# Second attention of a two-layer decoder: table, keys and outputs in pieces, and the diagonal of maxima moved to ScalarE

## The diff under test

- The bias table's high part (`hk_hi`, ScalarE) and low part (`hk_lo`, GpSimd) are made in eight pieces of one pair each, one a pair, where it was one activation and two subtractions.
- The keys' high and low parts are made for each of the two key heads by itself; the first is done before the first query, the second after it (its low part during pair 0).
- The diagonal of maxima is made by ScalarE, eight activations of 128 x 128 a pair, in place of two VectorE products of 128 x 512.
- ScalarE does the next pair's queries (`swa_hi`) before the two sinks and not behind them; the outputs' parts (`out_hi`, `out_lo`) are made one chunk a pair from pair 2 on.
- GpSimd subtracts three of the weight units by halves, one half a pair.
- TensorE takes more steps of the output projection beside pairs 6 and 7, and fewer behind pair 7. In the first attention the sums of the first pair come two steps earlier (k == 2, was 4).

```diff
@@ -440,19 +442,32 @@
                 low(2 * i + 1, 1)
 
             low(U_Q + 1, (U_Q + 1) % 2)
-            pool.wait_ge(hankel_hi_ready, 1)
-            for half in range(2):
-                heads = slice(half * HEADS // 2, (half + 1) * HEADS // 2)
+
+            def hankel_low(j):
+                pool.wait_ge(hankel_hi_ready, j + 1)
+                heads = slice(2 * j, 2 * j + 2)
                 nc.gpsimd.tensor_tensor(hk_lo[:, heads, :], hank[:, heads, :], hk_hi[:, heads, :].bitcast(F32),
                                         ALU.subtract).then_inc(hankel_lo_ready, 1)
+
+            def low_half(u, half):
                 if half == 0:
+                    pool.wait_ge(w_hi_ready, u + 1)
+                for q in (2 * half, 2 * half + 1):
+                    c = slice(q * UNIT // 4, (q + 1) * UNIT // 4)
+                    ins = nc.gpsimd.tensor_tensor(w_lo[:, u % 2, c], stage[:, u % 2, c], w_hi[:, u % 2, c].bitcast(F32),
+                                                  ALU.subtract)
+                if half == 1:
+                    ins.then_inc(w_lo_ready, 1)
+
+            hankel_low(0)
+            for j in range(PAIRS - 1):
+                hankel_low(j + 1)
+                if j < PAIRS - 2:
+                    low_squares(swa_sq_lo, swa_sq_hi, 0, swa_squared, j + 4, swa_squares_split)
+                if j == 0:
                     low(U_Q + 2, (U_Q + 2) % 2)
-
-            for j in range(PAIRS - 2):
-                low_squares(swa_sq_lo, swa_sq_hi, 0, swa_squared, j + 4, swa_squares_split)
-                if j % 2 == 1:
-                    u = U_Q + 3 + j // 2
-                    low(u, u % 2)
+                else:
+                    low_half(U_Q + 3 + (j - 1) // 2, (j - 1) % 2)
             u = U_Q + PAIRS // 2 + 2
             low(u, u % 2)
             assert (u + 1) % 2 == 0
@@ -762,37 +777,59 @@
                 u = U_Q + v
                 split(u // 2 + SLOT, u, u % 2)
 
+            def hankel_hi(j):
+                heads = slice(2 * j, 2 * j + 2)
+                nc.scalar.activation(hk_hi[:, heads, :], hank[:, heads, :], ACT.Copy).then_inc(hankel_hi_ready, 1)
+
+            def key_hi(g):
+                act.wait_ge(swa_normed, 1)
+                for half in range(2):
+                    ins = nc.scalar.activation(kd_hi[64 * half:64 * half + 64, g, :], qkn[64 * g:64 * g + 64, 1, :],
+                                               ACT.Copy)
+                ins.then_inc(key_hi_ready, 1)
+
             swa_square(0, qkn[:, 1, :])
             split_q(1)
             swa_rstd(0)
             act.wait_ge(hank_landed, 16)
-            nc.scalar.activation(hk_hi[:], hank[:], ACT.Copy).then_inc(hankel_hi_ready, 1)
+            hankel_hi(0)
             swa_square(1, q_raw[:, 0, :])
-            act.wait_ge(swa_normed, 1)
-            for g in range(2):
-                for half in range(2):
-                    ins = nc.scalar.activation(kd_hi[64 * half:64 * half + 64, g, :], qkn[64 * g:64 * g + 64, 1, :],
-                                               ACT.Copy)
-            ins.then_inc(swa_hi_ready, 1)
             swa_rstd(1)
+            key_hi(0)
             swa_hi(0)
+            key_hi(1)
             swa_square(2, q_raw[:, 1, :])
-            split_q(2)
+
+            def swa_diags(j):
+                for e in range(2):
+                    act.wait_ge(swa_max_ready, 2 * j + e + 1)
+                    after(act, swa_sinks_done, 2 * j - 1 + e)
+                    for qb in range(TB):
+                        ins = nc.scalar.activation(swa_diag[:, e, qb * P:(qb + 1) * P], ident, ACT.Identity,
+                                                   scale=nm[:, e, qb:qb + 1])
+                    ins.then_inc(swa_diag_ready, 1)
+
             for j in range(PAIRS - 1):
+                hankel_hi(j + 1)
+                if j >= 2:
+                    out_hi(1, swa_out_stored, j - 2)
+                swa_diags(j)
                 swa_rstd(j + 2)
-                if j == 5:
-
-                    for c in range(4):
-                        out_hi(1, swa_out_stored, c)
-                swa_probs(j)
+                for kb in range(TB):
+                    swa_exp(j, kb)
                 swa_hi(j + 1)
+                for e in range(2):
+                    swa_sink(j, e)
+                if j == PAIRS - 2:
+                    out_hi(1, swa_out_stored, 5)
                 if j + 2 < PAIRS:
                     swa_square(j + 3, q_raw[:, j % 2, :])
                 swa_rec(j)
-                if j % 2 == 1:
+                if j == 0:
+                    split_q(2)
+                elif j % 2 == 1:
                     split_q(3 + j // 2)
-            for c in range(4, 6):
-                out_hi(1, swa_out_stored, c)
+            swa_diags(PAIRS - 1)
             swa_probs(7)
             out_hi(1, swa_out_stored, 6)
             swa_rec(7)
@@ -1117,7 +1154,7 @@
                                        op0=ALU.mult, op1=ALU.mult).then_inc(swa_normed, 1)
 
             def swa_lo(i):
-                dve.wait_ge(swa_hi_ready, i + 2)
+                dve.wait_ge(swa_hi_ready, i + 1)
                 after(dve, swa_scores_done, TB * i)
                 for e in range(2):
                     own, other = slice(64 * e, 64 * e + 64), slice(64 - 64 * e, 128 - 64 * e)
@@ -1130,24 +1167,26 @@
                 h_lo(FILL_Q, c)
             V.tensor_tensor(v_t[:], ps[:, 2, :], rst[:, 0, :], ALU.mult).then_inc(v_t_ready, 1)
             V.memset(swa_vx[:, :, :, HD:2 * HD], 1.0)
-            swa_norm(0, qkn[:, 1, :], qkn[:, 1, :], 3)
-            swa_query_raw(0)
-            swa_norm(1, q_raw[:, 0, :], qkn[:, 0, :], 2)
-            swa_query_raw(1)
-            dve.wait_ge(swa_hi_ready, 1)
-            for g in range(2):
+
+            def key_lo(g):
+                dve.wait_ge(key_hi_ready, g + 1)
                 for half in range(2):
                     ins = V.tensor_tensor(kd_lo[64 * half:64 * half + 64, g, :], qkn[64 * g:64 * g + 64, 1, :],
                                           kd_hi[64 * g:64 * g + 64, g, :].bitcast(F32), ALU.subtract)
-            ins.then_inc(swa_lo_ready, 1)
-            swa_lo(0)
-
+                ins.then_inc(key_lo_ready, 1)
+
+            swa_norm(0, qkn[:, 1, :], qkn[:, 1, :], 3)
+            swa_query_raw(0)
             dve.wait_ge(v_turned, 1)
             for g in range(2):
                 src = ps[:, 7, :].rearrange("p (b n) -> p b n", b=TB)[:, :, HD * g:HD * g + HD]
                 for half in range(2):
                     ins = V.tensor_scalar(swa_vx[:, g, :, 2 * HD * half:2 * HD * half + HD], src, -0.5, None, ALU.mult)
             ins.then_inc(swa_v_ready, 1)
+            swa_norm(1, q_raw[:, 0, :], qkn[:, 0, :], 2)
+            key_lo(0)
+            swa_query_raw(1)
+            swa_lo(0)
 
             def swa_max(j):
                 for e in range(2):
@@ -1162,14 +1201,11 @@
                     dve.wait_ge(swa_max_found, 2 * j + e + 1)
                     V.tensor_scalar(nm[:, e, :], nm[:, e, :], nsink[:, bass.ds(2 * j + e, 1)], None,
                                     ALU.min).then_inc(swa_max_ready, 1)
-                    dve.wait_ge(swa_max_ready, 2 * j + e + 1)
-                    after(dve, swa_sinks_done, 2 * j - 1 + e)
-                    V.tensor_tensor(swa_diag[:, e, :].rearrange("p (b n) -> p b n", b=TB),
-                                    ident[:, None, :].to_broadcast([P, TB, P]),
-                                    nm[:, e, :, None].to_broadcast([P, TB, P]), ALU.mult).then_inc(swa_diag_ready, 1)
 
             def swa_den(j):
 
+                if j == 0:
+                    dve.wait_ge(key_lo_ready, 2)
                 for e in range(2):
                     dve.wait_ge(swa_out_done, 2 * j + e + 1)
                     dve.wait_ge(swa_sinks_ready, 2 * j + e + 1)
@@ -1187,18 +1223,19 @@
                 swa_max(j)
                 if j:
                     swa_out(j - 1)
+                if j >= 2:
+                    out_lo(1, FILL_OUT_B, j - 2)
                 swa_norm(j + 2, q_raw[:, (j + 1) % 2, :], qkn[:, 0, :], 2)
                 if j + 2 < PAIRS:
                     swa_query_raw(j + 2)
-                if j == 5:
-                    for c in range(4):
-                        out_lo(1, FILL_OUT_B, c)
+                if j == 0:
+                    key_lo(1)
                 swa_lo(j + 1)
                 swa_den(j)
+            out_lo(1, FILL_OUT_B, 5)
             swa_max(7)
             swa_out(6)
-            for c in range(4, 7):
-                out_lo(1, FILL_OUT_B, c)
+            out_lo(1, FILL_OUT_B, 6)
             swa_den(7)
             swa_out(7)
             out_lo(1, FILL_OUT_B, KC - 1)
@@ -1298,7 +1335,7 @@
                 wh = w_hi[:, s, :].rearrange("p (t k n) -> p t k n", t=2, k=KC)
                 wl = w_lo[:, s, :].rearrange("p (t k n) -> p t k n", t=2, k=KC)
                 for k in range(KC):
-                    if k == 4 and sum_before is not None:
```

(19 more changed lines are left out.)

## The computation

```python
def _swa_sink_attention(h, w_q, g_q, k_band, v_band, sinks, rel_bias, w_out):
    q = _rmsnorm((h @ w_q).reshape(bsz, seq, SWA_Q_HEADS, HEAD_DIM), g_q)
    qb = q.reshape(bsz, nblk, WINDOW, SWA_KV_HEADS, SWA_GROUP, HEAD_DIM)
    s = jnp.einsum('bnqkgd,bnjkd->bnkgqj', qb, k_band) * (HEAD_DIM ** -0.5)
    s = s + bias[None, None]                       # bias = rel_bias[bucket(distance)]
    s = jnp.where(mask[None, :, None, None], s, -jnp.inf)
    p = jax.nn.softmax(jnp.concatenate([s, sink], axis=-1), axis=-1)[..., :-1]
    o = jnp.einsum('bnkgqj,bnjkd->bnqkgd', p, v_band)
    return o.reshape(bsz, seq, SWA_Q_HEADS * HEAD_DIM) @ w_out
```

## Baseline

| | us |
|---|---|
| median of 3 runs | 1234.91 (1232.08 to 1237.37) |
| profiled execution, its own time | 1231.83 |
| its span in the trace | 1230.0 |
| TensorE matmuls busy | 1185.0 (96%) |
| VectorE / ScalarE / GpSimd busy | 576.5 / 480.2 / 559.3 |
| mean granted TensorE clock | 0.991 |

### One profiled run, no edit

The page is one execution under the profiler, slowest core; times in us unless marked ns, Lnnn a source line. Parts: engine busy times, 40 slices in busy tenths (PEclk is TensorE's granted clock), DMA queues, the critical chain, the costliest instruction groups (busy, mean ns, idle before and its releaser), DMA issues.

```text
span 1230.0 us, 15042 instructions
## 1 busy us (share of the span) xinstructions
PE 1185.0 (96%) x5634; PEld 985.2 (80%) x5634; DVE 576.5 (47%) x717; ACT 480.2 (39%) x594; POOL 559.3 (45%) x383
## 2 busy tenths in 40 slices
PE   6999999989999999999999799989999999999998
PEld 6887888877888888888888588877888888888887
DVE  5857878866633100234223778986643200233100
ACT  5348778854322211122224555653422111222121
POOL 4512533524566544565445602224565544555542
PEclk9999999989999999999999899999999999999999
DMA  6221121122233344223332201112233322333331
GB/s 223 84 69 35 35 68 34 34 69 69 69 103 102 103 135 138 79 92 103 103 102 74 97 1 35 35 35 57 80 103 102 103 84 87 103 102 102 98 109 34
DMA packets 142236, 101.20 MB, mean 82 GB/s; under 512 B 3128, under 2 KB 141552, under 8 KB 142192
## 3 DMA queue, kind: packets, MB, share of 16 engines
q1 hardware_dynamic: 142128, 100.56, 27.7%
q10 hardware_dynamic: 64, 0.03, 0.0%
HBM read 98.47 MB, written 2.12 MB: 82 GB/s over the span
## 4 chain that ended last, share of the span: by engine, by line
PE 67%; issue 15%; DVE 8%; POOL 6%; ACT 3%; DMA 1%; SPq 0%; POOLq 0%; ACTq 0%; DVEq 0%
PE ps L1221 21%; PE ps L1222 21%; PE ps L1223 21%; POOL w_lo L412 5%; POOL fox_sq_lo L419 1%; DVE xn_lo L864 1%; DVE rst L836 1%; DVE swa_diag L1167 1%; DVE x_hat L857 1%; ACT w_hi L471 1%; DMA x_in<-in_x 1%; ACT q_hl L733 0%; DVE q_hl L1124 0%; DVE sqt L840 0%; PE ps L1543 0%
## 5 line engine op out<-in xcount | busy, mean ns | idle before, releaser
L412 POOL TENSOR_TENSOR w_lo<-stage,w_hi 128x512 fp32r<-128x512 f32 x356 | 520.5, 1492 | 476.8 <-ACT w_hi L471 470.1
L471 ACT ACTIVATE w_hi<-stage 128x2048 fp32r<-128x2048 f32 x88 | 168.4, 1914 | 476.3 <-PE ps L1223 471.4
L1221 PE MATMUL ps<-xn_hi,w_hi 128*128 128x512 f32 x720 | 285.8, 397 | 0.4 <-issue 0.3
L1222 PE MATMUL ps<-xn_lo,w_hi 128*128 128x512 f32 x720 | 280.9, 390 | 0.0
L1223 PE MATMUL ps<-xn_hi,w_lo 128*128 128x512 f32 x720 | 280.8, 390 | 0.0
L1221 PE MATMUL ps<-r_hi,w_hi 128*128 128x512 f32 x512 | 199.8, 390 | 0.0
L1223 PE MATMUL ps<-r_hi,w_lo 128*128 128x512 f32 x512 | 199.3, 389 | 0.0
L1222 PE MATMUL ps<-r_lo,w_hi 128*128 128x512 f32 x512 | 199.2, 389 | 0.0
L1221 PEld LDWEIGHTS ps<-xn_hi,w_hi 128*128 128x128 f32 x720 | 135.7, 188 | 31.3 <-issue 3.1
L1222 PEld LDWEIGHTS ps<-xn_lo,w_hi 128*128 128x128 f32 x720 | 135.6, 188 | 29.1 <-issue 1.9
L1223 PEld LDWEIGHTS ps<-xn_hi,w_lo 128*128 128x128 f32 x720 | 135.5, 188 | 28.6
(11 more groups left out here) (207 smaller groups left out, 1623.9 us busy)
## 6 DMA issues: line engine op xcount, KB each, us to landing
stage<-in_w_up SPq DMA_DIRECT2D x32, 1024.0 KB, 5.4
stage<-in_w_down SPq DMA_DIRECT2D x32, 1024.0 KB, 5.5
stage<-in_w_in_a SPq DMA_DIRECT2D x16, 512.0 KB, 5.1
stage<-in_w_in_a SPq DMA_DIRECT2D x4, 1024.0 KB, 6.3
stage<-in_w_out_a SPq DMA_DIRECT2D x4, 1024.0 KB, 5.0
stage<-in_w_q_b SPq DMA_DIRECT2D x4, 1024.0 KB, 5.0
stage<-in_w_out_b SPq DMA_DIRECT2D x4, 1024.0 KB, 5.0
x_in<-in_x SPq DMA_DIRECT2D x4, 512.0 KB, 7.5
```

The lines of the kernel that those rows point to most:

```text
L412: ins = nc.gpsimd.tensor_tensor(w_lo[:, s, c], stage[:, s, c], w_hi[:, s, c].bitcast(F32), ALU.subtract)
L471: nc.scalar.activation(w_hi[:, s, :], stage[:, s, :], ACT.Copy).then_inc(w_hi_ready, 1)
L1221: mm(out_, st_hi, mv_hi, start=start, stop=False)
L1222: mm(out_, st_hi, mv_lo, start=False, stop=False)
```

## Forecast, written ahead of the run

TensorE was taken to bound the second attention's stretch, though not full there. The terms 3.5 + 4 + 4 + 2.5 - 1.5 = 12.5 us off 1234.9 us gave about 1222 us, range 1214 to 1230.

## Timing with the edit

The kernel now needs 1.4% less time.

The changed kernel took 1216.44 us, median of 4 runs (1214.69 to 1220.01), against 1234.89 us for the kernel before on the same chip (4 runs): a ratio of 0.9859, 95% interval 0.9843 to 0.9875, or 18.4 us by medians. The span of the profiled execution went from 1230.0 to 1213.2 us, 16.8 us.

The account below looks back on a forecast made before the run.

Parts of the forecast that it names:

- wait ahead of the first rough scores: Start of second attention: an eighth of the table and half the keys ahead of the first query save 3.5 of 4.5 us.
- waits for the queries of pairs 1 to 7: Second attention's pairs: converting the next query ahead of the sinks removes some 4 of the other 6.1 us of query waits.
- waits for the diagonal: Second attention: taking the diagonal of maxima off VectorE removes some 4 of the 5.9 us the biased scores wait.
- low clock in the second attention: TensorE around 700 to 710 and 810 to 820 us: shorter gaps give back perhaps 2.5 of 3.4 us.
- waiting that comes back behind the last pair: Behind the last pair: fewer output pieces are left there, so some 1 to 1.5 us of waiting returns.
- the two terms of the pairs: Second attention: query waits (some 4 of 6.1 us) and diagonal waits (some 4 of 5.9 us) taken away.
- ScalarE's added work: Eight 128 x 128 activations a pair, about 0.3 us each, 2.5 us a pair; in most pairs the next projection covers them.
- the way to a slower kernel that was named: ScalarE finishes diagonals about 2 us behind the projection in every pair, costing 16 us, some 1238 us; chance of slower 0.06.

## Review

### Why the prediction was right in its direction and short by 6 us

The forecast was 1222 us, range 1214 to 1230; the kernel took 1216.4 us against 1234.9.

**Main cause.** TensorE limits the second attention, and before the change it was kept waiting there, mostly for the queries of the next pair of heads. Of the 16.8 us by which the span fell, 8.7 came from the start of that stage and 7.7 from its pairs up to pair 6; 2.3 came from the first attention, and from pair 6 on the stage lost 1.8.

In the pairs two things held the queries back. On ScalarE the two sinks of a pair's softmax (1.26 us) stood ahead of the queries' high part; on VectorE the diagonal of maxima, 0.69 us alone and 1.74 us beside GpSimd's weight subtraction, stood ahead of the outputs and the next queries' norm. In the kernel before, GpSimd subtracted weights beside every second pair, as here in pair 2:

```profile
738.33 5.93 POOL L412 TENSOR_TENSOR w_lo<-stage,w_hi 128x512 fp32r<-128x512 f32 x4 [3.50 <-ACT w_hi L471]
...
739.68 1.73 DVE L1167 TENSOR_TENSOR swa_diag<-kept,nm 128x512 fp32r<-128x512 f32 x1
```

Pairs 2 and 4, with such a diagonal, took 17.5 us, and pairs 1, 3 and 5 took 16.25. The change removes both causes: a pair takes 15.4 us. With only the sinks ahead of the queries again the kernel took 1223.9 us, with only the diagonal on VectorE again 1228.6 us, with both 1230.3 us. The single losses, 7.5 and 12.1 us, do not add, since in a pair the later of the two counts. With the diagonal on VectorE the span grew by 11.6 us: 6.9 in the pairs and 4.3 around pair 6, where a wait for an output part grew from 4.2 to 8.0 us.

The terms of the forecast, in us saved, beside what the traces show for each:

| term | forecast | by the traces |
|---|---|---|
| wait ahead of the first rough scores | 3.5 | 3.6 |
| waits for the queries of pairs 1 to 7 | 4 | 8.3 |
| waits for the diagonal | 4 | 5.9 |
| low clock in the second attention | 2.5 | 2.0 |
| waiting that comes back behind the last pair | -1.5 | -1.3 |
| earlier sums in the first attention | none | 2.3 |
| new wait for an output part in pair 6 | none | -4.2 |
| sum | 12.5 | 16.6 |

So the step that was mis-sized is the two terms of the pairs, 8 us for 14.2. That the two terms left out, 2.3 and -4.2 us, nearly cancel is luck.

**The start of the stage: the size was right, most of the reason wrong.** The prediction took 3.5 of the 4.5 us ahead of the first rough scores (from which the maxima are taken) away, because fewer of the keys and of the bias table come ahead of the first query on ScalarE. The wait went from 4.47 to 0.89 us. With all four key copies ahead again but the table still in pieces it was 4.52 us, and the kernel took 1220.0 us. So the keys were the reason and the table's 3.61 us on ScalarE were not: before, the square of the first query came right behind the table, but it still had to wait 0.27 us for that query's raw values from VectorE, and it began 7.30 us behind the stage's first sum of squares both before and after the change. And only some 1.3 of the 3.6 us come from the keys' high parts on ScalarE. The other 2.3 lie on VectorE, which with all the keys ahead made four of their low parts, 3.85 us, ahead of the first query's, and with the change makes two, 1.37 us.

The other 5.1 us of the start are a wait that is gone and the clock. Before, TensorE waited for the first pair's diagonal:

```profile
709.04 0.47 PE L1561 MATMUL ps<-q_hl,kd_hi 128*128 128x512 f32 x1 [2.55 <-DVE swa_diag L1167]
```

That diagonal of 0.69 us took 4.95 us, from 701.82 to 706.77 us, beside a subtraction of the table on GpSimd of 4.58 us that ended at 706.22 us. With GpSimd's table pieces at 1.3 us the start no longer suffers even where the diagonal is on VectorE (22.7 us to the first exact scores, 22.5 with the change, 31.2 before), so the table in pieces is enough to do away with this wait. The Trainium skill, page "SBUF — State Buffer", section "Who interferes with whom", says that a VectorE instruction with two inputs in SBUF contends with a GpSimd instruction that reads SBUF, and that the shared port is held exclusively, so that the one that issued first blocks the other. The end of that diagonal, 0.55 us behind the end of the subtraction, agrees.

**The two waits in the pairs: right in sign, mis-sized and in part wrongly booked.** The prediction took 4 us off the query waits behind the first, by converting the queries ahead of the sinks, and another 4 us off the 5.9 us in which TensorE waited for the diagonal itself. No wait of either kind of more than 0.2 us is left in the pairs. The query rows had 6.1 us, and by the starts of TensorE's instructions those waits cost 8.3, as a wait of 0.6 us in the rows was one of 0.9. Of the three waits for the diagonal the one in pair 6, 2.38 us, is only covered by the new wait there: with one output step moved out of its way TensorE waited 2.50 us for the diagonal. And the diagonal's place acts mostly on the queries: with it back on VectorE, TensorE did not wait for it at the start and in the pairs; it waited 5.3 us for queries, and 9.3 us for output parts (5.5 with the change), which VectorE makes later in its order. Only the direct releaser of each wait was read, and not what else the slow engine has queued behind the operation.

**The clock: near in size, by another way.** The prediction gave back 2.5 of 3.4 us, read from two rows of 10 us. By the matmuls that followed each other at 0.43 instead of 0.23 us, the low clock cost 4.1 us before: 2.5 behind the first wait, where it lasted from ahead of 700 us, and 1.6 in pair 6. Both stretches are gone, but a new one costs 2.1 us behind the new wait in pair 6, which the prediction did not see. So 2.0 us came back.

**The wait it did not see.** In pair 6 the change has TensorE take the fifth step of the output projection, and it waits 4.17 us there for the low part of output chunk 4, which VectorE makes later. With that one step moved behind pair 7's rough scores the stage was 3.65 us shorter, so the change holds a loss of that size there. The kernel took 1214.6 us (0.9830 of before, the change 0.9859); the two intervals overlap, so the time alone does not show it.

**The returned wait behind the last pair.** The 1 to 1.5 us forecast there is found: TensorE waits 1.30 us for an output part. The stretch behind pair 7's first exact scores is nevertheless 1.3 us shorter, since 2.7 us of matmuls moved ahead of it.

**The line left out of the sum.** Earlier sums in the first attention, two steps, shorten one wait from 2.58 to 1.22 us; with that line undone it was 2.58 us again and the kernel took 1218.5 us. Behind the longer wait the clock was also low, 0.94 from 80 to 110 us against 1.00, some 1.5 us. It was as low once behind the shorter wait, so this part is not surely the line's. With small differences between the two executions, 2.3 us of the span's 16.8 came from there. The prediction did not count it.

**ScalarE's added work** was sized right. A 128 x 128 activation was put at 0.3 us: eight take 2.67 us. The next projection covers the diagonals but for 0.2 us, so the way to a slower kernel that was named did not occur. The tightest place is pair 6, where no full projection hides them: with the fifth step moved away, TensorE waited 2.50 us for the diagonal there.

Open: whether the bias table whole, with the diagonal on ScalarE, would have done at the start, and what the subtraction of the weight units by halves is worth by itself, were not run.

### What to carry to other kernels

Where an engine works in its written order, the gain of moving an operation off it is not only the wait for that operation but the delay of all that stands behind it: follow the engine's queue to the next thing that the limiting engine needs. When two engines prepare the same operand, the later of the two counts, and undoing either takes away much of what both had won; undo both together before adding them up. Work pulled forward to fill a gap must have its operand ready there, or it becomes the gap.

### What the runs showed of the hardware that was not expected

The granted clock behind one and the same wait differs from execution to execution. In the first attention, in code that is the same in all the kernels, TensorE waits 2.94 to 2.96 us near 262 us. Here are the change, and the kernel with the diagonal on VectorE, from 255 to 275 us:

```profile
255.00:275.00 20.00, 17.06 (x74) 13.79 (x73) 10.81 (x18) 9.17 (x16) 5.39 (x4) 0.83 0.16 53
```

```profile
255.00:275.00 20.00, 16.63 (x86) 13.23 (x85) 13.13 (x22) 11.24 (x18) 5.42 (x4) 1.00 0.16 53
```

The clock was 0.83 in five of the eight profiled executions and 1.00 in three. From the end of this wait to the first output projection near 290 us the five took 28.5 to 28.8 us and the three 26.4, so 2.1 to 2.4 us are at stake without a change of the code. It is less than the 3.4 us that 0.83 over 20 us suggests, since TensorE stood still in a part of the low stretch. Shorter waits do it too: behind one wait of 1.22 us in the first attention the clock stayed at 1.00 in the change and was 0.75 over the 5 us from 95 us in the kernel with one output step moved behind pair 7's rough scores. The two levels are seen in single matmuls, which follow each other at 0.23 us at 2.4 GHz and at 0.43 us at 1.2 GHz. The Trainium skill, page "TensorE: Matmul & The Clock Gate", section "What's actually happening", says that the gate follows how busy TensorE has been recently, and that the window in which this is taken does not start over with the kernel; the trace agrees as far as the same wait comes out both ways. For comparing kernels it means that spans are best compared by stage.
